# Expert gate and up products over pairs of feed-forward tiles, 512 moving columns at a time

## The diff under test

Gate/up steps now take two feed-forward tiles. A load holds, for two tiles, gate and up columns (512) of **half** of the contraction (4 of 8 blocks), so a step takes two loads and 24 matmuls of 512 columns. The eleventh tile stays alone: one load, 24 matmuls of 256 columns. An item has 6 steps where it had 11. Silu, the multiply, the transposes' copies and the low parts of hidden tiles are done on 256 columns at a time. The load count, load size and slots are the same. DVE makes the low part of load `q+2` ahead of the wait for Silu; before it stood behind.

```
-M_TURN = UF - 3
+M_STEPS = (UF + 1) // 2
+M_TURN = M_STEPS - 2
...
+                for step in range(M_STEPS):
+                    h = M_STEPS * i + step
+                    wide, parts_of = (4 * P, 2) if step < M_STEPS - 1 else (2 * P, 1)
+                    for part in range(parts_of):
+                        q = m_load(i, 2 * step + part)
+                        pe.wait_ge(v_mlo, q + 1)
...
+                        n_k = KD // parts_of
+                        for j in range(n_k):
+                            k = part * n_k + j
+                            cols = slice(k * P, (k + 1) * P)
+                            for m, (x, w) in enumerate(((XT_HI, hi), (XT_HI, lo), (XT_LO, hi))):
+                                mm = pe.matmul(bank(h % 2, 0, wide), r32(x[:, cols]), w[:, j, :],
...
                     mm.then_inc(s_mgu, 1)
-                    if f:
-                        turn_hidden(i, f - 1)
-                    if f == M_TURN and i + 1 < ITEMS:
+                    if step:
+                        turn_hidden(i, step - 1)
+                    if step == M_TURN and i + 1 < ITEMS:
                         turn_rows(i + 1)
```

ACT, at the second load of a step:

```
+                    if p < UF and p == m_tiles(step)[-1]:
+                        n = len(m_tiles(step)) * P
                         act.wait_ge(s_mgu, h + 1)
-                        if h >= 4:
-                            act.wait_ge(s_mtr, h - 3)
-                        act.activation(HG[h % 4], bank(h % 2, 0, P), ACT.Silu).then_inc(a_msg, 1)
...
+                        act.activation(HG[h % 2][:, 0:n], bank(h % 2, 0, n), ACT.Silu).then_inc(a_msg, 1)
+                        if step:
+                            hidden_turned_high(h - 1)
```

DVE:

```
+                        if q + 2 < ALL_M:
+                            moe_low(q + 2)
+                        if p < UF and p == m_tiles(step)[-1]:
+                            n = len(m_tiles(step)) * P
                             v.wait_ge(a_msg, h + 1)
...
+                            v.tensor_tensor(HG[h % 2][:, 0:n], HG[h % 2][:, 0:n], bank(h % 2, n, 2 * n), ALU.mult).then_inc(v_mh, 1)
+                            if step:
+                                turned_low(h - 1)
-                        n = q + 2
-                        if n < ALL_M:
-                            moe_low(n)
```

More of the change, by code:

```diff
@@ L334, in build @@
         OE = [m_out[:, i * D:(i + 1) * D] for i in range(2)]
-        HG = [m_hg[:, i * P:(i + 1) * P] for i in range(4)]
+        HG = [m_hg[:, i * 2 * P:(i + 1) * 2 * P] for i in range(2)]
         HB = R12[:, (M_HI + M_SLOTS - RING) * RING_W:][:, 0:TILES * D].rearrange("p (t d) -> p t d", t=TILES)
@@ L572, in m_source, with m_tiles @@
             return moe_down_in[e, :, at:at + m_words(p)]
+        def m_tiles(step):
+            return range(2 * step, min(2 * step + 2, UF))
         def m_item(q):
@@ L1298, in turn_rows, with turn_hidden @@
                 mm.then_inc(s_mxt, 1)
-            def turn_hidden(i, f):
-                h = UF * i + f
+            def turn_hidden(i, step):
+                h = M_STEPS * i + step
                 pe.wait_ge(v_mh, h + 1)
@@ L1304, in turn_hidden @@
                     pe.wait_ge(v_mhl, h - 1)
-                pe.transpose(bank(2 + h % 2, 0, P), HG[h % 4], ident).then_inc(s_mtr, 1)
+                for j in range(len(m_tiles(step))):
+                    mm = pe.transpose(bank(2 + h % 2, j * P, (j + 1) * P), HG[h % 2][:, j * P:(j + 1) * P], ident)
+                mm.then_inc(s_mtr, 1)
             pe.wait_ge(a_hb, 2 * TILES)
@@ L1309, in _ @@
             for i in range(ITEMS):
[L1310 to L1324, removed]
+                for step in range(M_STEPS):
+                    h = M_STEPS * i + step
+                    wide, parts_of = (4 * P, 2) if step < M_STEPS - 1 else (2 * P, 1)
+                    for part in range(parts_of):
+                        q = m_load(i, 2 * step + part)
+                        pe.wait_ge(v_mlo, q + 1)
+                        if part == 0:
+                            if step == 0:
+                                pe.wait_ge(v_mxl, i + 1)
+                            if h >= 2:
+                                pe.wait_ge(v_mh, h - 1)
+                        hi, lo = (r32(w).rearrange("p (k c) -> p k c", c=wide) for w in (M_HIGH[q % M_HI], M_SLOT[q % M_SLOTS]))
+                        n_k = KD // parts_of
[4 more added lines that the diff above has]
+                                mm = pe.matmul(bank(h % 2, 0, wide), r32(x[:, cols]), w[:, j, :],
+                                               start=(k == 0 and m == 0), stop=(k == KD - 1 and m == 2))
+                                if q and j == 0 and m == 0:
+                                    mm.then_inc(m_used, 1)
@@ L1338, in _ @@
                         f = 2 * c + j
-                        pe.wait_ge(v_mhl, UF * i + f + 1)
+                        pe.wait_ge(v_mhl, M_STEPS * i + f // 2 + 1)
                         for g in range(2):
@@ L1349, in _ @@
                     if c == 0:
-                        turn_hidden(i, UF - 1)
+                        turn_hidden(i, M_STEPS - 1)
         @block.scalar
@@ L1633, in hidden_turned_high @@
                 act.wait_ge(s_mtr, h + 1)
-                act.copy(r32(GT_HI[:, h % UF, :]), bank(2 + h % 2, 0, P)).then_inc(a_mhh, 1)
+                f = m_tiles(h % M_STEPS)
+                act.copy(r32(GT_HI[:, f.start:f.stop, :]), bank(2 + h % 2, 0, len(f) * P).rearrange("p (f t) -> p f t", t=P)).then_inc(a_mhh, 1)
             def move_out(i):
@@ L1657, in _ @@
                         move_out(i - 1)
-                    if p < UF:
-                        h = UF * i + p
+                    step = p // 2
+                    h = M_STEPS * i + step
+                    if p < UF and p == m_tiles(step)[-1]:
+                        n = len(m_tiles(step)) * P
                         act.wait_ge(s_mgu, h + 1)
-                        if h >= 4:
-                            act.wait_ge(s_mtr, h - 3)
-                        act.activation(HG[h % 4], bank(h % 2, 0, P), ACT.Silu).then_inc(a_msg, 1)
-                    if 1 <= p <= UF:
-                        hidden_turned_high(UF * i + p - 1)
+                        if h >= 2:
+                            act.wait_ge(s_mtr, h - 1)
+                        act.activation(HG[h % 2][:, 0:n], bank(h % 2, 0, n), ACT.Silu).then_inc(a_msg, 1)
+                        if step:
+                            hidden_turned_high(h - 1)
+                    if p == UF:
+                        hidden_turned_high(M_STEPS * (i + 1) - 1)
                     if p == UF + 1 and i + 1 < ITEMS:
@@ L1772, in rows_low, with turned_low @@
                     v.tensor_tensor(r32(XT_LO), psum[:, 6 * BANK:8 * BANK], high(XT_HI), ALU.subtract).then_inc(v_mxl, 1)
+                def turned_low(h):
+                    f = m_tiles(h % M_STEPS)
+                    v.wait_ge(a_mhh, h + 1)
+                    v.tensor_tensor(r32(GT_LO[:, f.start:f.stop, :]), bank(2 + h % 2, 0, len(f) * P).rearrange("p (f t) -> p f t", t=P),
+                                    high(GT_HI[:, f.start:f.stop, :]), ALU.subtract).then_inc(v_mhl, 1)
                 rows_low(0)
@@ L1777, in moe_items @@
                         q = m_load(i, p)
-                        if p < UF:
-                            h = UF * i + p
-                            v.wait_ge(a_msg, h + 1)
[L1781 to L1786, removed]
-                        n = q + 2
-                        if n < ALL_M:
-                            moe_low(n)
+                        step = p // 2
+                        h = M_STEPS * i + step
+                        if q + 2 < ALL_M:
+                            moe_low(q + 2)
+                        if p < UF and p == m_tiles(step)[-1]:
+                            n = len(m_tiles(step)) * P
+                            v.wait_ge(a_msg, h + 1)
+                            v.tensor_tensor(HG[h % 2][:, 0:n], HG[h % 2][:, 0:n], bank(h % 2, n, 2 * n), ALU.mult).then_inc(v_mh, 1)
+                            if step:
+                                turned_low(h - 1)
                         if p == UF:
[L1791 to L1794, removed]
+                            turned_low(M_STEPS * (i + 1) - 1)
                         if p == UF + 2 and i + 1 < ITEMS:
@@ L2444, in lay_out @@
     a["down"] = down.reshape(-1, UF, P, 2, BANK).transpose(0, 2, 3, 1, 4).reshape(-1, P, UF * D)
-    def expert_tiles(w):
-        return w[0].reshape(EXPERTS, KD, P, UF, 1, P).transpose(0, 3, 2, 1, 4, 5)
-    a["moe_gu"] = np.concatenate([expert_tiles(moe_w_gate), expert_tiles(moe_w_up)], 4).reshape(EXPERTS, UF, P, KD * 2 * P)
+    gu = np.stack([moe_w_gate[0], moe_w_up[0]], 2).reshape(EXPERTS, KD, P, 2, UF, P)
+    n = 2 * (UF // 2)
+    two = gu[:, :, :, :, 0:n].reshape(EXPERTS, 2, KD // 2, P, 2, n // 2, 2, P).transpose(0, 5, 1, 3, 2, 4, 6, 7).reshape(EXPERTS, n, P, KD * 2 * P)
```

(2 more changed lines are left out.)

## The program it belongs to

```
def swiglu(h, wg, wu, wd):
    return (jax.nn.silu(h @ wg) * (h @ wu)) @ wd

top_v, top_i = lax.top_k(logits, TOP_K)            # TOP_K = 2, N_EXPERTS = 8
w = jax.nn.softmax(top_v, axis=-1)
for e in range(N_EXPERTS):
    y = y + gates[:, e:e + 1] * swiglu(t, wg[e], wu[e], wd[e])
```

## Baseline

| what | us |
|---|---|
| median of 3 runs | 3126.11 |
| lowest and highest run | 3122.32, 3133.65 |
| span of the profiled execution (first to last instruction) | 3123.6 |
| expert stage in it, first gate/up matmul to the start of the last one | 2203.5 to 3050.6 |
| PE busy in the span | 2813.1 (90%) |
| DVE busy, ACT busy | 1793.2 (57%), 1319.5 (42%) |

### One profiled run, no edit

The page is one execution under the profiler, slowest core; times in us unless marked ns, Lnnn a source line. Parts: engine busy times, 40 slices in busy tenths (PEclk is TensorE's granted clock), DMA queues, the critical chain, the costliest instruction groups (busy, mean ns, idle before and its releaser), DMA issues.

```text
span 3123.6 us, 51528 instructions
## 1 busy us (share of the span) xinstructions
PE 2813.1 (90%) x21524; PEld 2501.3 (80%) x21524; DVE 1793.2 (57%) x2726; ACT 1319.5 (42%) x1934; POOL 319.9 (10%) x315
## 2 busy tenths in 40 slices
PE   6998998997699999979989989986899999999992
PEld 5997786676699899769978867675798999999992
DVE  2244555666622222352545556665688888888886
ACT  2124222444222122131342234432577777777773
POOL 0001221001200000100012210011100000000002
PEclk7999996999899999979999879998899999999996
DMA  5134211000121212232123110003799999999993
GB/s 215 68 123 158 94 73 61 1 1 10 54 74 63 93 68 71 85 143 74 55 98 110 57 60 1 1 14 149 281 365 367 358 370 355 371 351 380 351 371 122
DMA packets 76517, 477.41 MB, mean 153 GB/s; under 512 B 10225, under 2 KB 13809, under 8 KB 26865
## 3 DMA queue, kind: packets, MB, share of 16 engines
q1 hardware_dynamic: 52672, 316.84, 27.2%
q0 software_dynamic: 23616, 157.30, 13.3%
HBM read 455.49 MB, written 27.53 MB: 155 GB/s over the span
## 4 chain that ended last, share of the span: by engine, by line
PE 76%; DVE 10%; ACT 5%; issue 4%; DMA 3%; POOL 1%; SPq 0%; DVEq 0%; ACTq 0%
PE psum L1321 15%; PE psum L1220 10%; PE psum L839 8%; PE psum L1343 8%; PE psum L1250 4%; PE psum L1181 4%; PE psum L865 3%; PE psum L1128 3%; DMA ring<-in_ada 2%; PE psum L984 2%; PE psum L1086 2%; PE psum L999 2%; ACT stage_rounded L1626 2%; PE psum L1012 2%; PE psum L1113 1%
## 5 line engine op out<-in xcount | busy, mean ns | idle before, releaser
L1321 PE MATMUL psum<-stage_rounded 128*128 128x256 f32 x3728 | 572.4, 287 | 11.0 <-DVE stage_rounded L1704 4.3
L1321 PEld LDWEIGHTS psum<-stage_rounded 128*128 128x128 f32 x3728 | 513.8, 192 | 27.9 <-DVE stage_rounded L1704 12.1
L1704 DVE TENSOR_TENSOR ring_rounded<-ring,stage_rounded 128x2048 fp32r<-128x2048 f32 (+1 forms) x145 | 319.3, 2217 | 2.4 <-ACT stage_rounded L1626 2.4
L1704 DVE TENSOR_TENSOR stage_rounded<-stage,stage_rounded 128x2048 fp32r<-128x2048 f32 (+1 forms) x144 | 318.0, 2223 | 0.0
L1626 ACT CAST stage_rounded<-ring 128x2048 fp32r<-128x2048 f32 (+1 forms) x145 | 269.3, 1863 | 45.5 <-PE psum L1343 28.8
L1626 ACT CAST stage_rounded<-stage 128x2048 fp32r<-128x2048 f32 (+1 forms) x144 | 268.5, 1869 | 43.9 <-PE psum L1343 28.4
L1343 PE MATMUL psum<-stage_rounded 128*128 128x512 f32 x940 | 252.0, 394 | 0.1
L1521 ACT ACTIVATE stage<-psum,arena 128x640 f32<-128x640 f32 (+1 forms) x180 | 126.5, 706 | 232.2 <-DVE arena L2045 232.2
L1321 PE MATMUL psum<-ring_rounded,stage_rounded 128*128 128x256 f32 x760 | 215.9, 284 | 0.0
L1343 PEld LDWEIGHTS psum<-stage_rounded 128*128 128x128 f32 x940 | 175.1, 188 | 42.9 <-DVE stage_rounded L1704 3.7
L1128 PEld LDWEIGHTS psum<-stage 128*128 128x128 f32 x1008 | 135.5, 205 | 68.1 <-issue 36.2
(11 more groups left out here) (318 smaller groups left out, 5872.7 us busy)
## 6 DMA issues: line engine op xcount, KB each, us to landing
ring<-in_ada SPq DMA_DIRECT2D x48, 1024.0 KB, 5.1
ring<-in_moe_gu SPq DMA_DIRECT2D x48, 1024.0 KB, 7.4
ring<-in_moe_gu POOLq DMA_DIRECT2D x47, 1024.0 KB, 7.7
stage<-in_moe_gu SPq DMA_DIRECT2D x46, 1024.0 KB, 7.8
stage<-in_moe_gu POOLq DMA_DIRECT2D x46, 1024.0 KB, 7.5
ring<-in_unit SPq DMA_DIRECT2D x22, 1024.0 KB, 4.8
stage<-in_moe_down SPq DMA_DIRECT2D x22, 1024.0 KB, 7.7
stage<-in_moe_down POOLq DMA_DIRECT2D x22, 1024.0 KB, 7.8
```

The lines of the kernel that those rows point to most:

```text
L1321: mm = pe.matmul(bank(h % 2, 0, 2 * P), r32(x[:, cols]), w[:, k, :], start=(k == 0 and m == 0), stop=(k == KD - 1 and m == 2))
L1704: v.tensor_tensor(r32(w), w, high(M_HIGH[q % M_HI][:, 0:n]), ALU.subtract).then_inc(v_mlo, 1)
```

## Expected

PE was taken to set the time, with DVE and loads close behind. Terms -25.5 (wider matmuls), -31.8 (low parts ahead) and +8.5 (transposes) summed to -48.8 us, from 3126.1 to 3077 us; range 3060 to 3108.

## Timing with the edit

Run time went down by 1.6%.

The changed kernel takes 3073.26 us (median of 4 runs, 3070.29 to 3077.01) against 3127.91 for the kernel before (4 runs, 3122.32 to 3133.65). The ratio is 0.9835, 95% interval 0.9823 to 0.9846: 1.65% faster. The profiled execution took 3075.24 us, with a span of 3073.6.

What follows compares the result with a forecast made beforehand.

Steps and rivals of the forecast that it cites:

- What bounds: Whole stage: PE sets the time, DVE and loads close behind; one item without waits summed to 48.72 us.
- Low parts ahead: Gate/up weight loads: all 28.1 us of waits for DVE's low parts in 15 items go, -31.8 us.
- Wider matmuls: Gate/up on PE: 240 matmuls of 256 columns an item become 120 of 512, 1.50 us an item, -25.5 us.
- transposes: PE between 512-column products: five pairs at 0.32 and a single at 0.21 us an item, +8.5 us.
- The side estimate of 5.3 us: Gate/up matmuls: gain from fewer matmuls if each costs columns over 2.4 GHz plus about 2.5 ns; not used in the sum.
- That the terms stand apart: Whole stage: matmul, low-part and transpose terms were added as independent, -25.5 - 31.8 + 8.5 us.
- the waits only move: Rival at PE: it waits the same total elsewhere, for hidden tiles or high parts; -17 us, 3109, chance 0.08.
- Loads at nothing: Weight loads: faster items ask for 385 GB/s on average, in place of 363; cost put at nothing.
- its rival: Loads become the bound: average held at about 375 GB/s, 49.07 us an item, 27 us off, 3099, chance 0.13.
- two of its signs: Loads: ACT's high parts waiting for landings over some 2 us an item; items whose length is set by loads.
- SP's row transfers stay at the same load numbers: SP's queue: row transfers keep their place among the loads; listed under what costs nothing while PE covers it.
- DVE falls behind: Rival at DVE: it waits twice a step for ACT, low parts queued behind; 55 us slower, 3181, chance 0.05.

Runs made afterwards that it cites:

- e1: Kernel before with only DVE's low part of load q+2 made ahead of the wait for Silu, steps still 256 columns wide: 3094.85 us, ratio 0.9907.
- e6: Changed kernel with SP's next-row load six load numbers earlier and row store seven later, a repeat run: 3068.31 us, ratio 0.9814 to the kernel before.
- e2: Changed kernel with wide steps but the low part of load q+2 behind Silu again: 3132.77 us, ratio 1.0025 to the kernel before.
- e7: As e6, plus 0.5 MB copied DRAM to DRAM per item on SP's queue at the row load's old place: 3067.88 us, ratio 0.9812.

## Afterwards

### Why the prediction was right

The forecast was 3077 us, 48.8 us off; measured were 54.7 us off in the first comparison and 49.9 in the second (3124.57 to 3074.67). Step by step:

- **What bounds.** PE set the time, and the tally of one item held: without waits the narrow kernel takes 48.71 us an item (e1), against 48.72 summed from the earlier trace rows.
- **Low parts ahead, -31.8 us.** Shown by e1: 1.96 us an item, which over 17 items is 33.3 us; as a time 28.7 us between the medians (3123.57 to 3094.85), with an interval of about 20 to 37 that holds both.
- **Wider matmuls, -25.5 us, and transposes, +8.5 us.** Together they should take 1.00 us off an item without waits. From e1 to e6, both free of PE waits, it is 48.71 - 47.35 = 1.36 us, 23 us in all. The matmuls' spacing is as forecast. The transposes' term was mis-sized: a pair costs 0.27 us and not 0.32. Counting all of an item, 47.35 - 27.20 - 2.87 - 14.96 - 0.88 leaves 1.44 us for hidden transposes, against 1.30 in the same count for the narrow kernel: +0.14 an item, 2.4 us in place of 8.5. (Three of the five pairs stand between 512-column steps and cost 0.27; the two beside other work cost less.) The side estimate of 5.3 us for the matmuls takes 2.6 ns where the sentence has 2.5, which gives 5.1; the sum does not use it.
- **That the terms stand apart.** This was wrong as reasoning, though it cost the sum nothing. The rival "the waits only move" priced wide steps with today's waits at 3109; e2 comes nearest to that case and takes 3132.77. Waits do not stay at 1.87 us when steps get wider: Silu and multiply grow from 0.30 and 0.29 us in the chain of the earlier trace rows to 0.39 and 0.42 in that of e2, the hidden low part between multiply and next low part takes 0.34 (0.20 in the middle of an item before), and PE has half a wide step, 2.7 us, in hand instead of a whole narrow one, 3.0. Low parts ahead are what lets the wide steps pay. From e2 to the changed kernel the same edit is worth 51.03 - 48.05 = 2.98 us an item, from before to e1 1.96.
- **Loads at nothing.** This term was wrong; it was +12 us: 48.05 - 47.35 = 0.70 us an item, in six long items of 15. It was named as the cover least trusted, its rival was priced at 3099, and two of its signs came: ACT waited 80.6 / 15 = 5.4 us an item for landings where some 2 were to name the loads, and six items have a length set by loads. But the rival had the wrong cause. It is not the average: 385 GB/s are reached (388 in e6, 398 in e7, with no wait at PE). It is the order in SP's queue, where the row store, the row load and weight loads stand together; moving the store and the row load takes the long items away with the same bytes. So "SP's row transfers stay at the same load numbers" was the sentence that should have been costed: the loads' place was kept, while PE came to need them sooner.
- **DVE falls behind, 3181.** Not seen. DVE waits for Silu 49.8 us in 57 cases over 15 items, 0.87 us each, but it does so with both low parts made; before the 75 hidden low parts of 256 columns it waits 0.2 us in all.

The sum in items is 17 x (50.67 - 48.05) = 44.5 us. The stage as a whole, from the first gate/up to the last down matmul, went from 862.7 to 815.9 us, 46.8. The rest of the 50.0 us between the two spans lies outside it: the stage began 2.7 us sooner, and that start moves from 2200.8 to 2212.0 between the profiles of this study without any edit there. In items, the sum erred by 6 us of gain too few for the transposes, 1.5 too few for the low parts and 12 too many for the loads, which leaves 4.3. That the total came so close is thus in part luck: errors of opposite sign, and gains outside the 15 items that the sum did not have. The mechanism of the two large terms is what the runs bear out.

### What to carry to other kernels

When a step is made twice as wide, list what the next load waits for behind the step's end: a wait that cost 1.96 us an item before cost 51.03 - 47.35 = 3.68 here, and putting the preparation of the next load ahead of that wait can be what makes the wider step pay at all. When the bound engine gets faster, look not only at the mean rate of the loads but at each queue in its own order: a small transfer beside the loads, harmless at the old pace, here delayed the load behind it enough to stop PE. Placing such transfers elsewhere in the queue costs one number and is seen in the waits before it is seen in the median.

### What the runs showed of the hardware that was not expected

- A DMA share of 0.98 did not mean that the engines were full: the same stage ran at 0.98 with long items (383 GB/s) and at 1.00 without any (398 GB/s).
- Landing times of equal loads depended on what stood ahead of them on their own queue: at one time 16.6 us on SP's behind the rows against 9.4 on POOL's; for the down loads 12.7 us in the median on SP's against 9.6 on POOL's, and 7.9 against 8.9 after the rows were moved.
- A second transpose between 512-column products cost only some 0.06 us more than the one, 0.27 for the pair against 0.21 in the earlier trace rows, though the profile's chain gives each 0.11.
